# Keys and values kept as token rows in a fused attention and gated-delta layer on eight cores

**Profiler page.** How to read it: one execution, slowest core, us unless ns; L and a number is a source line. 1 busy time by engine, 2 the same in 40 slices (tenths; PEclk the granted TensorE clock), 3 DMA queues, 4 the chain that set the end, 5 groups by cost and what they waited for, 6 DMA issues and landing times. The chain is left out here.

```text
span 1126.0 us, 18862 instructions; the slowest of 8 cores (1103.8 to 1126.0 us)
## 1 busy us (share of the span) xinstructions
PE 1036.9 (92%) x7503; PEld 969.4 (86%) x7503; DVE 534.8 (47%) x988; ACT 311.8 (28%) x770; POOL 306.8 (27%) x445
## 2 busy tenths in 40 slices
PE   4987999999999999999999679899999997898996
PEld 4787767899999999999999568799898896688896
DVE  4740044325888888433443204335545555753323
ACT  5710133211111111112211025425425336331102
POOL 3510011121111221222222022661554554540001
PEclk9999999999999999999999869899999998999999
DMA  7538601423344444322123756554344412137831
GB/s 215 183 105 197 167 29 31 97 61 97 97 104 106 108 104 101 83 78 71 67 70 98 173 139 165 167 172 123 107 101 132 127 50 63 32 88 228 246 130 42
DMA packets 80316, 128.20 MB, mean 114 GB/s; under 512 B 28236, under 2 KB 34900, under 8 KB 80100
## 3 DMA queue, kind: packets, MB, share of 16 engines
q1 hardware_dynamic: 63444, 93.54, 30.4%
q10 hardware_dynamic: 16784, 33.46, 10.6%
HBM read 111.30 MB, written 15.66 MB: 113 GB/s over the span
## 5 line engine op out<-in xcount | busy, mean ns | idle before, releaser
L548 PE MATMUL big<-hH,wL 128*128 128x344 f32 (+1 forms) x960 | 312.3, 325 | 3.8 <-POOL wL L376 3.8
L550 PE MATMUL big<-hH,wH 128*128 128x344 f32 (+1 forms) x960 | 309.4, 322 | 0.0
L549 PE MATMUL big<-hL,wH 128*128 128x344 f32 (+1 forms) x960 | 308.4, 321 | 0.0
L548 PEld LDWEIGHTS big<-hH,wL 128*128 128x128 f32 x960 | 181.4, 189 | 8.7 <-POOL wL L376 4.9
L549 PEld LDWEIGHTS big<-hL,wH 128*128 128x128 f32 x960 | 181.5, 189 | 0.1
L550 PEld LDWEIGHTS big<-hH,wH 128*128 128x128 f32 x960 | 181.4, 189 | 0.0
L376 POOL TENSOR_TENSOR wL<-late_raw,wH 128x512 fp32r<-128x512 f32 x56 | 75.5, 1349 | 319.2 <-ACT wH L400 319.2
L913 PE MATMUL big<-own,late_raw 128*128 128x144 f32 x768 | 116.3, 300 | 24.6 <-DMA late_raw<-in_w_in 22.8
L913 PEld LDWEIGHTS big<-own,late_raw 128*128 128x128 f32 x768 | 105.6, 201 | 30.4 <-DMA late_raw<-in_w_in 24.3
L687 DVE TENSOR_TENSOR region<-big,inv_rms 128x344 f32<-128x344 f32 (+1 forms) x47 | 24.0, 518 | 178.5 <-PE big L550 164.4
L1401 ACT ACTIVATE window<-big 128x512 f32<-128x512 f32 (+3 forms) x125 | 59.7, 485 | 170.8 <-PE big L1634 46.9
(11 more groups left out here) (280 smaller groups left out, 1712.4 us busy)
## 6 DMA issues: line engine op xcount, KB each, us to landing
late_raw<-in_w_in SPq DMA_DIRECT2D x114, 256.0 KB, 4.7
late_raw<-in_w_in ACTq DMA_DIRECT2D x81, 256.0 KB, 3.4
region<-in_w_in SPq DMA_DIRECT2D x49, 256.0 KB, 4.6
window<-in_w_out SPq DMA_DIRECT2D x18, 512.0 KB, 8.0
wide_scratch<-region ACTq DMA_DIRECT2D x16, 521.5 KB, 5.7
region<-in_x_T SPq DMA_DIRECT2D x16, 520.0 KB, 5.3
window<-wide_scratch SPq DMA_DIRECT2D x10, 521.5 KB, 4.5
region<-in_w_out SPq DMA_DIRECT2D x10, 512.0 KB, 8.1
```

The source lines that it names most:

```text
L548: pe.matmul(o, wL[m % 2][:, k, :], hH[:, kk, a:b], start=first, stop=False)
L549: pe.matmul(o, wH[m % 2][:, k, :], hL[:, kk, a:b], start=False, stop=False)
L550: last = pe.matmul(o, wH[m % 2][:, k, :], hH[:, kk, a:b], start=False, stop=end)
```

**Starting point.**

| | us |
|---|---|
| time, median of 3 runs | 1121.35 (1120.88 to 1132.95) |
| the profiled execution's own time | 1127.82 |
| its span, slowest core | 1126.0 |
| spans of the eight cores | 1103.8 to 1126.0 |
| TensorE busy | 1036.9 (92%) |
| VectorE busy | 534.8 (47%) |
| ScalarE busy | 311.8 (28%) |
| GpSimd busy | 306.8 (27%) |
| DMA | 80,316 packets, 128.20 MB, 28,236 packets under 512 B |

**Computes.**

```python
h = rmsnorm(x) ; p = h @ w_in                       # q, k, v, gates, index, ...
conv_out = silu(causal_conv4(qkv_b))                # width 3 * 8 * 128
q_b, k_b = l2norm(q), l2norm(k); v_b = v
# per chunk and head, k and v as rows (token x feature):
m = I + strict_lower((k * beta) @ k.T * decay)
u, w = solve(m, [v * beta, k * beta * exp(gc)])
kd = k * exp(glast - gc)
v_new = u - w @ s ; o = qg @ s + qk @ v_new ; s = s * exp(gl) + kd.T @ v_new
y = x + concat([attention, o]) @ w_out
```

**Change tried.** After the convolution VectorE transposes the block in 32 x 32 squares into a second buffer, ScalarE applies Silu to that, and eight DMAs store it as token rows; keys are also stored as before, values no longer. The heads load keys and values as token rows. N_turn is left with the two query tiles. GpSimd turns its own 16 x 16 blocks and a second tile U16 is loaded beside T16, so F_first is gone. The weave's places, the order of the late blocks and the buffers of the output panels are set anew.

```diff
@@ stage one: ScalarE
                 def wide_finish(s):
-                    act.wait_ge(convolved, w - FIRST_CONV + 1)
-                    nc.scalar.activation(ybuf[:, :], ybuf[:, :], ACT.Silu).then_inc(silued, 1)
-                    count[0] += 1
+                    j = w - FIRST_CONV
+                    act.wait_ge(y_turned, j + 1)
+                    for of in (ybuf[:, :],) * (j < H) + (ynat,):
+                        nc.scalar.activation(of, of, ACT.Silu).then_inc(silued, 1)
+                        count[0] += 1
                     act.wait_ge(silued, count[0])
-                    act.dma_start(scratch["wide"][w, :, :], ybuf[:, :]).then_inc(wide_stored, 16)
+                    if j < H:
+                        act.dma_start(scratch["wide"][w, :, :], ybuf[:, :]).then_inc(wide_stored, 16)
+                    for b in range(P // BLOCK):
+                        rows = slice(b * BLOCK, (b + 1) * BLOCK)
+                        to = scratch["natural"][j, 0:NT, :, rows].rearrange("n (b t) f -> t (n b) f", t=BLOCK)
+                        act.dma_start(to, ynat[rows, 0:SEQ].rearrange("t (b f) -> t b f", f=BLOCK)).then_inc(nat_stored, 16)
+                        act.dma_start(scratch["natural"][j, NT, 0:DEC_T, rows], ynat[(b + 1) * BLOCK - DEC_T:(b + 1) * BLOCK, SEQ:]).then_inc(nat_stored, 16)
@@ stage one: VectorE, after convolve(ybuf)
+                    dve.wait_ge(convolved, j + 1)
+                    dve.wait_ge(rel_done, len(units))
+                    if j:
+                        dve.wait_ge(nat_stored, 16 * NAT_STORES * j)
+                    V.transpose(ynat[:, 0:SEQ], ybuf[:, 0:SEQ])
+                    V.transpose(ynat[:, SEQ:], ybuf[:, CONV_OUT - BLOCK:]).then_inc(y_turned, 1)
@@ stage one: SyncE, at its end
                 sp.wait_ge(wide_steps, 6 * len(WIDE))
+                sp.wait_ge(nat_stored, 16 * NAT_STORES * (H + 1))
+                sp.wait_ge(nat_cleared, 3)
+                load_natural_keys(sp, scratch, R, keys_nat_loaded, 0)
+                load_natural_values(sp, scratch, R, values_nat_loaded, 0)
                 load_values(sp, scratch, R, v_loaded)
...
-                sp.wait_ge(wide_stored, 16 * len(WIDE))
+                sp.wait_ge(nat_stored, 16 * NAT_STORES * 2 * H)
@@ the loads of a head (values alike; the old load of yv is gone)
+def load_natural_keys(eng, scratch, R, loaded, h):
+    to = R["natk"][h % 2]
+    eng.dma_start(to[:, 0:NT, :], scratch["natural"][h, 0:NT, :, :].rearrange("n t f -> t n f")).then_inc(loaded.sem, 16)
+    eng.dma_start(to[0:DEC_T, NT, :], scratch["natural"][h, NT, 0:DEC_T, :]).then_inc(loaded.sem, 16)
@@ SyncE: the inverse's blocks
                     sp.dma_start(scratch["block_t"].rearrange("t b r c -> (t b) r c"), block_t[:, :, :]).then_inc(inverse_out.sem, 16)
-                    wait(sp, inverse_out, h, 16)
+                    sp.dma_start(scratch["block_u"].rearrange("t b r c -> (t b) r c"), block_a[:, :, :]).then_inc(inverse_out.sem, 16)
+                    wait(sp, inverse_out, h, 32)
                     for b in range(DIAGS):
                         rows = slice(b * DIAG, (b + 1) * DIAG)
+                        sp.dma_start(U16[rows, :, rows], scratch["block_u"][0:NT, b, :, :].rearrange("t r c -> r t c")).then_inc(t16_loaded.sem, 16)
@@ GpSimd: end of the inversion
+                    pool.tensor_copy(block_a[:, :, :], block_t[:, :, :].rearrange("p r c -> p c r")).then_inc(inverted.sem, 1)
@@ TensorE: N_turn
-                    of = [keys(h, n, t) for t in range(2 * i, min(2 * i + 2, TILES)) for n in range(2)]
-                    if i == N_PAIRS - 1:
-                        of += [queries(h, k) for k in range(OWN_TILES)]
-                    for k, tile in enumerate(of):
-                        last = pe.transpose(quad(turn_bank("N_turn", h, i))[:, k, :], tile, ident)
+                    for k in range(OWN_TILES):
+                        last = pe.transpose(quad(turn_bank("N_turn", h, i))[:, k, :], queries(h, k), ident)
@@ TensorE: F_first, gone; w4 reads U16
-                    for t in range(lo, hi):
-                        last = pe.transpose(quad(f_banks(h, "first")[g % 2])[:, t - lo, :], T16[:, t, :], ident)
-                        last = pe.matmul(quad(f_banks(h, "w4")[g])[:, t - lo, :], B4[h % 2][:, t, :], TU[:, t, 1, :], start=True, stop=True)
+                        last = pe.matmul(quad(f_banks(h, "w4")[g])[:, t - lo, :], B4[h % 2][:, t, :], U16[:, t, :], start=True, stop=True)
@@ the weave
-O_COUNTS = [8, 8, 16]
+O_COUNTS = [5, 10, 17]
 ORDER = (
-    (0.078, 0.554, D_STEPS), (0.072, 0.942, E_STEPS), (0.568, 1.000, F_STEPS), (0.146, 0.632, N_STEPS), (0.000, 0.759, A_STEPS), ...
+    (0.108, 0.465, D_STEPS), (0.072, 0.911, E_STEPS), (0.510, 1.000, F_STEPS), (0.325, 0.668, N_STEPS), (0.034, 0.819, A_STEPS), ...
```

More of the change, by code:

```diff
@@ L39 @@
 CONV = 4
+BLOCK = 32
+NAT_STORES = 2 * P // BLOCK
 C_Q, C_K, C_V, C_Z = 0, 1024, 1280, 1536
@@ L185, in project_window @@
         qi = parts[7].rearrange("p (j t) -> p j t", j=IH // 2)
+        ynat = parts[7][:, 0:SEQ + BLOCK]
         raw = [part.rearrange("p (k c) -> p k c", k=CK) for part in parts[8:]] + late_raw
@@ L389, in _ @@
                     low_part(m)
+                pool.wait_ge(wide_steps, 6 * len(WIDE))
+                for place in (*R["natk"], R["natv"]):
+                    pool.memset(place[:, NT, :], 0.0).then_inc(nat_cleared, 1)
             @block.scalar
@@ L863, with shared_tensors @@
 assert ROWS_TILES == H
-def shared_tensors(region, place):
+def shared_tensors(region, window, place):
     row = [P, SAMPLE_FROM + P]
     index, free, qi, raw = Place(region, 0, FREE_FROM), Place(region, FREE_FROM, QI_FROM), Place(region, QI_FROM, QI_FROM + TILES * P), Place(region, QI_FROM + TILES * P, REGION)
-    R = {"yk": [index.take(row)], "yv": [index.take(row)], "yq": [index.take([P, OSAMPLE_FROM + P]) for _ in range(3)]}
-    R["qs"], R["xn"] = index.take([P, KV, GROUP * DEC_T]), index.take([P, P])
+    R = {"yk": [index.take(row)], "decays": index.take([P, TILES, P]), "yq": [index.take([P, OSAMPLE_FROM + P]) for _ in range(3)]}
+    R["xn"] = index.take([P, P])
     R["step"] = [free.take([P, TILES, P]) for _ in range(2)]
-    R["decays"] = qi.take([P, TILES, P])
+    R["U16"], R["qs"] = qi.take([P, NT, P]), qi.take([P, KV, GROUP * DEC_T])
     R["B4"] = [raw.take([P, NT, P])]
-    kinds = {"yk": (3, row), "yv": (1, row), "vb": (3, [P, TILES, P]), "kd": (2, [P, TILES, P]), "A": (2, [P, TILES, P]), "B4": (1, [P, NT, P]), "yq": (1, [P, OSAMPLE_FROM + P])}
+    kinds = {"yk": (3, row), "vb": (3, [P, TILES, P]), "kd": (2, [P, TILES, P]), "A": (2, [P, TILES, P]), "B4": (1, [P, NT, P]), "yq": (1, [P, OSAMPLE_FROM + P]),
+             "natk": (2, [P, TILES, P])}
     for n, (count, shape) in kinds.items():
         R[n] = R.get(n, []) + [place.take(shape) for _ in range(count)]
-    for n in ("nat", "TU"):
-        R[n] = place.take([P, TILES, 2, P])
+    R["natv"], R["TU"] = place.take([P, TILES, P]), place.take([P, TILES, 2, P])
+    R["rows"] = window[:, place.at - 4 * TILES * P:place.at - 2 * TILES * P]
     return R
@@ L885, in load_convolved @@
     loaded = y_loaded[h % 2].sem
-    for n, place in enumerate((R["yk"][h % 4], R["yv"][h % 2])):
-        eng.dma_start(place[:, 0:CONV_OUT], scratch["wide"][FIRST_CONV + n * H + h, :, :]).then_inc(loaded, 16)
+    eng.dma_start(R["yk"][h % 4][:, 0:CONV_OUT], scratch["wide"][FIRST_CONV + h, :, :]).then_inc(loaded, 16)
     eng.dma_start(R["yq"][h % 4][:, 0:OWN_OUT], scratch["own"][h, :, :]).then_inc(loaded, 16)
@@ L914, in late_chunk, with load_natural_values @@
     last.then_inc(late_steps_done, 1)
+def load_natural_keys(eng, scratch, R, loaded, h):
+    to = R["natk"][h % 2]
+    eng.dma_start(to[:, 0:NT, :], scratch["natural"][h, 0:NT, :, :].rearrange("n t f -> t n f")).then_inc(loaded.sem, 16)
+    eng.dma_start(to[0:DEC_T, NT, :], scratch["natural"][h, NT, 0:DEC_T, :]).then_inc(loaded.sem, 16)
+def load_natural_values(eng, scratch, R, loaded, h):
+    to = R["natv"]
+    eng.dma_start(to[:, 0:NT, :], scratch["natural"][H + h, 0:NT, :, :].rearrange("n t f -> t n f")).then_inc(loaded.sem, 16)
+    eng.dma_start(to[0:DEC_T, NT, :], scratch["natural"][H + h, NT, 0:DEC_T, :]).then_inc(loaded.sem, 16)
@@ L917, in output_rows, with first_panels @@
 def output_rows(R):
[L919 to L927, removed]
+    return R["rows"].rearrange("p (n t) -> p n t", n=KT)
+def first_panels(R, late_raw):
+    return [late_raw[0:2], late_raw[2:4]] + [[R["yk"][i][:, 0:ROWS_TILES * P].rearrange("p (k c) -> p k c", k=ROWS_TILES)] for i in range(2)] + [[R["natk"][0][:, 0:ROWS_TILES, :]]]
@@ L929, in second_panels @@
+def second_panels(R, K, own):
     own_flat = own[:, :, :].rearrange("p k t -> p (k t)")
     flat = [own_flat, K["kT"].rearrange("p k t -> p (k t)"), K["vN"].rearrange("p t k d -> p (t k d)")]
-    pieces = [late_raw[2 * i:2 * i + 2] for i in range(2)]
```

(81 more changed lines are left out.)

115 lines of the change are left out of this document (48 added, 67 removed).

**Predicted.** The prediction took TensorE to set the time in the stage with the heads. It summed 1121 - 25 (transposes) + 4 (weight waits) + 5 (hand-over) = 1105 us, range 1090 to 1132.

**Outcome.** The edit cost 0.7% of the run time.

The changed kernel took 1129.52 us (median of 8 runs, 1121.49 to 1134.79) against 1121.12 us before (8 runs). The ratio is 1.007, with a 95% interval of 1.0047 to 1.0092: slower by 0.7%, about 8 us, where 1105 us had been forecast.

What follows compares the result with a forecast made beforehand.

Steps and rivals of the forecast that it cites:

- the longer path of the inverse hides in the segment's slack: Heads: storing and loading a second tile should hide in the segment's slack; nothing was charged for it.
- 208 transposes less are 30.6 us, of which 25 come out: Heads: 26 x 8 = 208 transposes leave TensorE's queue, 30.6 us; 25 us credited since TensorE is not quite full.
- The price of 0.147 us: Heads: cost of each TensorE transpose in a run, taken as 9.4/64.
- the credit: Heads: 25 us taken off the time for the transposes that leave TensorE's queue.
- small packets take 53 ns each of the DMA engines, 13.6 us per block: Stage one: 4,096 packets of 128 B per block at 53 ns take 13.6 us of all 16 engines; it fits.
- The rival in which small packets starve the weights: Stage one: at 86 ns per packet TensorE stalls 3 us or more per block, about 1145 us; slower by over 1%: 0.21.
- ScalarE's eight issues take about 3.4 us and fit into its 5 us gap: Stage one: one Silu (1.06) and eight issues of some 0.4 us take 4.5 us, inside 5.07 between high parts.
- The charge of 4 us for stage one: Stage one: 4 us added for weight waits, as the small-packet stores fit without much room.
- the hand-over costs 5 us: Hand-over to the heads: two natural loads (1 MB) and the last small-packet stores join busy engines, some 5 us.

**Why the prediction was wrong.**

The change keeps keys and values as token rows, so that TensorE need not transpose them, and has GpSimd turn the inverse's 16 x 16 blocks into a second tile. The kernel came out 0.7% slower (ratio 1.007, 1.0047 to 1.0092), 1129.5 us instead of the 1105 us forecast. **The main cause is the second tile's way through HBM: one more store and eight more loads per head on SyncE's single queue. With these nine DMAs left out the kernel took 0.9926 of the time before, 16 us less than as changed.** The prediction had put this path at nothing, and that is the step that failed. By the mean of the eight cores in one execution each, the stage with the heads was 16.3 us shorter than before without these DMAs and only 3.4 us shorter with them, while stage one and the hand-over to the heads lost 5.1 us.

The chain of waits of the changed kernel between 846 and 876 us, the longest pieces in order of time (start, us, what), shows the main cause:

```profile
846.50 1.62 SPq L914
...
850.11 1.81 SPq L947
852.02 1.60 SPq L1299
853.67 6.26 DMA block_u_scratch<-block_a
860.30 0.43 SPq L1307
...
864.55 1.49 SPq L1310
...
868.09 3.67 DMA window<-block_t_scratch
871.81 1.16 PE big L1650 x8
```

SyncE fetches for the next heads the queries (L914) and the rows of values and keys (L953 to L947), stores the two tiles of blocks (L1299 and the next), waits for them to land, issues eight loads of the second tile U16 (L1307), then eight of the first, T16 (L1310), and at 871.81 TensorE starts w4 (L1650), the first step that uses the blocks, which had waited 3.05 us. GpSimd had both tiles ready at 846.19. The same head in the kernel before:

```profile
847.64 0.21 POOL L1387 TENSOR_TENSOR block_t<-block_t,outer 72x14 f32<-72x14 f32 x1
847.89 0.32 SPq L1250 DMA_DIRECT2D block_t_scratch<-block_t  x1
849.99 3.64 SPq L1258 DMA_DIRECT2D window<-block_t_scratch  x8
864.37 0.60 PE L1601 MATMUL big<-constants,window 128*128 128x128 f32 x4
```

There 5.8 us lay between GpSimd's end and the last load's issue, and the first use came 10.7 us later (some 9 us of slack, as such a load took 2.0 us to land in the median). Now GpSimd's end and the last load's issue are 22.3 us apart: 5.8 behind the loads of the next heads, which SyncE issues first, 7.9 for two stores instead of 2.1 for one, and 8.6 for sixteen issues instead of 3.6 for eight. So the slack is gone, and only a part of that is the second tile's own; the rest is what stands ahead of it on the queue and what it shares the DMA engines with. On the cost of a store whose landing is waited for, the Trainium skill (DMA: Bandwidth & Descriptors, Anatomy of one DMA, the GpSimd path) puts a fixed cost of about 2 us mostly on the write receipt, heaviest for HBM. These stores are issued by SyncE; this trace agrees that landing outweighs issue, with 2.1 us for the store before and 6.26 us for the second one here, both of 72 KB.

How much TensorE's queue gave up is read from a run of eight transposes of the blocks in the kernel before:

```profile
734.11 1.04 PE L1601 MATMUL big<-constants,window 128*128 128x128 f32 x8
```

Point by point:

- **That the longer path of the inverse hides in the segment's slack: failed**, and it is the largest miss: 16 us by the ratios, 12.9 in the mean of the heads. When w4 and its followers waited for the first tile alone, with all DMAs kept, the ratio was 0.9976 (0.9942 to 1.0009), so the later release of w4 is about half (6.8 of 12.9 us in the heads, 0.0094 of 0.0144 in the ratio); the rest goes with the DMAs being there and is not clear of noise. Fetching the blocks ahead of the convolved keys and queries and the key rows of the head after next did not help: w4's wait fell from 5.2 to 1.5 us, but the transposes of the queries waited 35.6 us and the ratio was 1.0307.
- **That 208 transposes less are 30.6 us, of which 25 come out: mis-sized, and held back by the wait above.** The price of 0.147 us divides a group's busy time by its count, which charges the tail of every short run. The eight above are busy 1.04 us with 0.27 us for one, so they start every 0.11 us; eighteen put back in a run started every 0.109 us. So 208 are an estimated 22.7 us, less than the credit. The second tile's DMAs left out, 16.3 us of them came out in the heads, so TensorE's work did set most of the pace there; with them, 3.4 us. The means add up: 22.7 us of work less, 15.9 us of waits more (32.7 to 48.6) and up to 2.5 us of clock lost more (14.2 to 16.7) leave 4.3. The new waits are those for the blocks (5.2 us) and for VectorE's update of the state (12.7 us instead of some 2). With 18 transposes per head put back as dead work, 15.7 us in all, the kernel took 1.0091 of the time before, 0.2% more than as changed, and the heads 4.4 us more. TensorE takes its steps in order, and most of the work put back filled time in which it had waited.
- **That small packets take 53 ns each of the DMA engines, 13.6 us per block: failed, on the dear side.** (With half of the first queue's packets at 114 ns, its mean of 86 gives some 58 ns for the others, not 53.) ScalarE's queue went from 10.6% to 12.9% of the engines' time with 67,456 packets more. Counting out the 4.3 MB of value stores that went, at that queue's average, leaves an estimate of 10 ns for a small packet. The rival in which small packets starve the weights did not happen either.
- **That ScalarE's eight issues take about 3.4 us and fit into its 5 us gap: failed.** They took 6.3 us in the block looked at, and TensorE waited 3.9 to 5.5 us in all for low parts in the last blocks of stage one, where it had waited for none before. With the value blocks stored by two DMAs each, that wait fell to 1.4 to 1.9 us and the kernel took 1.0051, an interval that overlaps the changed kernel's. The charge of 4 us for stage one came out at 2.9 us, for this other reason. The key blocks have two Silus and nine issues, not one and eight, yet between 250 and 440 us, where most of them lie, TensorE did not wait on the four cores.
- **That the hand-over costs 5 us: the sign was right, the term was too large.** Between the last wide product and the heads it is 26.0 us before and 28.2 after in the mean, but 34.2 and 30.5 on the slowest cores. SyncE puts four loads of token rows ahead of the late weight panels; that these are the cause was not tested.
- The new places of the weave were not priced. Going back is no gain: with the old places the changed kernel took 1.0385.

What stays open: why the reads of the state wait more with the new places (fewer steps between an update and the next read, or VectorE's other work ahead of it), how much of the late blocks the loads of rows ahead of them cost, and what the eight removed transposes of the blocks alone are worth; none of these was run by itself.

**What to carry to other kernels.**

Work taken from a nearly full engine pays only until the next thing that it waits for: find in the chain what the next step in that engine's order needs, and when that is due once the work is gone, or put dead work in and see what it costs. Price the work by the interval between starts in a timeline, not by a group's busy time over its count. When work moves from an engine to a DMA round trip, price the round trip as issue, landing and all that stands ahead of it on the same queue, against the time at which its consumer stands in the order. Here a wait also cost clock: TensorE's granted clock fell behind it (0.58 over 8 us after a wait of 6.17), and in the two slowest kernels tried the clock loss in the heads was twice that of the changed one (35.5 and 33.6 us against 16.7). A DMA issued from a computing engine costs that engine its issue time; many small ones need a gap as long as their sum.

**What the runs showed of the hardware that was not expected.**

After a wait of 6.17 us for the blocks, TensorE's granted clock was 0.58 over the 8 us from 774 to 782, and eight matmuls took 2.08 us; at 871.81, behind a wait of 3.05 us, eight of the same took 1.16.

An issue on ScalarE's queue took 0.33 us for the old store of 128 rows (all 16 of them 326 to 327 ns), and for the new store of 1,024 pieces of 128 B the median was 0.82 us, up to 1.9; the tiny stores beside it (16 rows of 128 B) took 0.58 at least, 6.3 us at most. Their transfer was cheap: 3.3 us to landing for 128 KB, and the engines' share hardly rose. The Trainium skill (DMA: Bandwidth & Descriptors, Issuing engines are not separate DMA queues) says that the time to initiate a DMA is usually small beside the DMA itself. This trace agrees for one DMA (0.82 us of issue, 3.3 to landing), but eight in a row held ScalarE 6.3 us, and with two issues instead TensorE's wait behind them fell from 3.9 to 5.5 us to 1.4 to 1.9.

VectorE's transpose of 128 x 1,024 in 32 x 32 squares took 1.25 us, no more than a pass of its other operations over that width (1.31 us for a convolution step).
